# The last tile of a hybrid decoder's tile stage: operations reordered on VectorE, ScalarE and TensorE

**Profile.** The page is one execution under the profiler, slowest core; times in us unless marked ns, Lnnn a source line. Parts: engine busy times, 40 slices in busy tenths (PEclk is TensorE's granted clock), DMA queues, the critical chain, the costliest instruction groups (busy, mean ns, idle before and its releaser), DMA issues. The chain is left out here.

```text
span 1911.6 us, 36012 instructions
## 1 busy us (share of the span) xinstructions
PE 1855.1 (97%) x13682; PEld 1555.8 (81%) x13682; DVE 1289.6 (67%) x2197; ACT 715.7 (37%) x1421; POOL 672.5 (35%) x548
## 2 busy tenths in 40 slices
PE   7999999899799999999999899999999999999999
PEld 5997888666587777777777687999999999877776
DVE  5655677777457567656766665968888888555565
ACT  5544444454344444444445222223223233211110
POOL 4663323100146233332334333444545545222221
PEclk9999999899999999999999999999999999999999
DMA  5675221843201244322321312122322322333222
GB/s 188 203 219 157 78 106 62 192 104 104 75 14 23 57 150 104 84 61 60 98 67 35 144 67 78 58 76 70 91 77 67 98 70 70 119 137 139 94 95 98
DMA packets 206261, 186.01 MB, mean 97 GB/s; under 512 B 64409, under 2 KB 179986, under 8 KB 205962
## 3 DMA queue, kind: packets, MB, share of 16 engines
q1 hardware_dynamic: 204906, 182.63, 31.3%
q0 software_dynamic: 144, 1.08, 0.3%
q10 hardware_dynamic: 1040, 0.00, 0.0%
HBM read 139.77 MB, written 43.93 MB: 96 GB/s over the span
## 5 line engine op out<-in xcount | busy, mean ns | idle before, releaser
L2299 POOL TENSOR_TENSOR s_b_latT<-s_b_latT_hi,s_b_latT_lo 128x1024 f32<-128x1024 f32 x64 | 153.8, 2403 | 327.4 <-DVE s_b_latT_lo L2371 327.4
L2398 DVE TENSOR_REDUCE s_b_ssq<-s_b_ksq 128x8 f32<-128x512 f32 x256 | 172.3, 683 | 116.3 <-ACT s_b_ksq L2243 114.5
L2243 ACT ACTIVATE s_b_ksq<-sm_ps 128x512 f32<-128x512 f32 x256 | 152.9, 598 | 205.1 <-PE sm_ps L2491 167.4
L2491 PE MATMUL sm_ps<-s_b_wk_hi,s_b_latT_hi 128*128 128x512 f32 x512 | 207.2, 405 | 5.6 <-ACT s_b_ksq L2243 5.4
L2491 PE MATMUL sm_ps<-s_b_wk_hi,s_b_latT_lo 128*128 128x512 f32 x512 | 200.6, 392 | 0.0
L2491 PE MATMUL sm_ps<-s_b_wk_lo,s_b_latT_hi 128*128 128x512 f32 x512 | 200.1, 391 | 0.0
L3420 DVE TENSOR_TENSOR f_y<-sm_ps,f_y 128x1024 f32<-128x1024 f32 x80 | 97.6, 1223 | 99.5 <-PE sm_ps L3612 99.2
L3612 PE MATMUL sm_ps<-f_wd_hi,f_hid_hi 128*128 128x512 f32 x352 | 140.7, 400 | 0.6 <-DVE f_s L3390 0.6
L3612 PE MATMUL sm_ps<-f_wd_lo,f_hid_hi 128*128 128x512 f32 x352 | 140.6, 399 | 0.0
L3612 PE MATMUL sm_ps<-f_wd_hi,f_hid_lo 128*128 128x512 f32 x352 | 139.2, 395 | 0.0
L3517 PE MATMUL sm_ps<-f_t_hi,f_s_hi 128*128 128x256 f32 (+1 forms) x456 | 129.7, 284 | 0.0
(11 more groups left out here) (483 smaller groups left out, 5081.0 us busy)
## 6 DMA issues: line engine op xcount, KB each, us to landing
p_latn<-in_cache_kv_latent SPq DMA_DIRECT2D x256, 128.0 KB, 2.0
f_hid_raw<-s_hid SPq DMA_DIRECT2D x11, 1032.0 KB, 4.9
f_wd_raw<-in_w_down SPq DMA_DIRECT2D x11, 1024.0 KB
f_a_raw<-in_w_gate SPq DMA_DIRECT2D x21, 512.0 KB, 3.9
f_a_raw<-in_w_up SPq DMA_DIRECT2D x21, 512.0 KB, 4.9
s_hid<-f_ea SPq DMA_DIRECT2D x44, 128.0 KB, 1.7
t_w_raw<-in_w_in SPq DMA_DIRECT2D x8, 640.0 KB, 6.8
t_seg<-s_acs SPq DMA_DIRECT2D x9, 512.0 KB, 5.1
```

Source lines behind the costliest of these rows:

```text
L2243: out(act.activation(ksq[j % 2][:, :], ps[:, 3 + j % 2, :], ACT.Square, scale=QK ** -0.5), "sq_done")
L2299: out(pool.tensor_tensor(out=flat(latT), in0=flat(latT_hi).bitcast(F32), in1=flat(latT_lo).bitcast(F32), op=ALU.add), "sum_done")
L2398: out(dve.tensor_reduce(ssq[p][:, GP * g + j, :], by_head(ksq[j % 2][:, :], NOPE), AXX, ALU.add), "red_done")
L2491: ins = pe.matmul(ps[:, 3 + j % 2, :], l[g % 2][:, c, j, :], w[:, c, :], start=(c == 0 and l is latT_hi and w is wk_hi), stop=(c == 1 and ...
```

**Starting point.**

| | before |
|---|---|
| median of 3 runs | 1913.43 us (1913.05 to 1914.89) |
| profiled execution, its own time | 1913.33 us |
| profiled execution, span | 1911.6 us |
| mean granted TensorE clock | 0.988 |
| TensorE busy | 1855.1 us (97%) |
| VectorE busy | 1289.6 us (67%) |
| ScalarE busy | 715.7 us (37%) |
| GpSimd busy | 672.5 us (35%) |

**Task.**

```python
def ssd_branch(z, xpad, dt_raw, h0, segments, ...):
    xa = silu(causal_conv(xpad, conv_w, conv_b))     # 4 taps
    xs, Bm, Cm = split(xa)
    ...                                              # per chunk, in ssd_scan:
    seg = acs[:, :, :, None, :] - acs[:, :, None, :, :]
    Lmat = exp(where(causal, seg, -inf))
    scores = einsum('bcihn,bcjhn->bcijh', Ch, Bh) * Lmat * dtc
    y_diag = einsum('bcijh,bcjhp->bcihp', scores, xf)
    states = einsum('bcjhn,bcjh,bcjhp->bchpn', Bh, decay * dtc, xf)
    h = h * chunk_decay + states                     # carried from chunk to chunk
    y_off = einsum('bcihn,bchpn,bcih->bcihp', Ch, h_in, exp(acs))
    y = y_diag + y_off + d_skip * xs
    y = y * silu(z)
    yg = y * rsqrt(mean(y * y) + EPS)                # per group

def block_causal_attention(q, k, v):                 # blocks of 128 queries
    s = where(causal, q @ k.T * ATTN_SCALE, -inf)
    return softmax(s) @ v
```

**Patch.** For the last tile alone: on VectorE its segments come ahead of its convolution, the outputs of the tile before are cut into four pieces that stand around the conv gate, the mask comes ahead of the output gate and of the scaling, and the maximum of attention unit 0 comes ahead of the z gate and the y norm. On ScalarE the exp of the segments comes ahead of the copy of z and of the tanh. On TensorE the state product of the tile before stands between the turns of xs and the turn of B, where it stood ahead of both.

```diff
--- before.py
+++ after.py
@@ -805,12 +805,18 @@
             copy_xs(t)
             if t == LAST:
                 square_y(t - 1)
-            if t < LAST:
+            if t < LAST - 1:
                 keep_raw(t + 1)
                 first_tap(t + 1)
                 tanh_conv(t + 1)
                 copy_z(t + 1)
                 exp_seg(t + 1)
+            if t == LAST - 1:
+                keep_raw(LAST)
+                first_tap(LAST)
+                exp_seg(LAST)
+                copy_z(LAST)
+                tanh_conv(LAST)
         act.preload_act_table_set("natural_log_exp_and_others")
 
         def last_state():
@@ -820,7 +826,7 @@
 
         return (lambda: square_y(LAST)), last_state
 
-    def vector(dve):
+    def vector(dve, first_maximum):
         def norm_x(t):
             R = rows(t)
             dve.wait_ge(S["x_rstd"], t + 1)
@@ -976,16 +982,31 @@
             out(ins, "seg_done")
 
         def outputs(t):
+            outputs_of_state(t)
+            outputs_of_chunk(t)
+            skip_outputs(t)
+            gate_outputs(t)
+
+        def outputs_of_state(t):
             C = chunk(t)
             dve.wait_ge(S["yo_ready"], FROM["yo_ready"] + t + 1)
             after(dve, "y_normed", t)
             out(dve.tensor_tensor(out=by_head(y[0:C, :], SP_), in0=by_head(ps[0:C, 5, :], SP_),
                                   in1=bc(dts[0:C, EACS, t, :], SP_, 2), op=ALU.mult), "yo_taken")
+
+        def outputs_of_chunk(t):
+            C = chunk(t)
             dve.wait_ge(S["yo_taken"], FROM["yo_taken"] + t + 1)
             out(dve.tensor_tensor(out=y[0:C, :], in0=y[0:C, :], in1=ps[0:C, yd_bank(t), :], op=ALU.add), "yd_taken")
+
+        def skip_outputs(t):
+            C = chunk(t)
             dve.wait_ge(S["yd_taken"], FROM["yd_taken"] + t + 1)
             dve.wait_ge(S["dx_ready"], t + 1)
             dve_steps(dve, dve.tensor_tensor(out=y[0:C, :], in0=y[0:C, :], in1=dx[0:C, :], op=ALU.add))
+
+        def gate_outputs(t):
+            C = chunk(t)
             dve.wait_ge(S["z_silu"], FROM["z_silu"] + t + 1)
             out(dve.tensor_tensor(out=y[0:C, :], in0=y[0:C, :], in1=z[t % 2][0:C, :], op=ALU.mult), "y_done")
 
@@ -1080,23 +1101,32 @@
         convolve_first()
         silu_conv(0)
         segments(0)
-        for t in range(NT + 1):
+        for t in range(LAST):
             if t >= 1:
                 outputs(t - 1)
-            if 1 <= t < LAST:
                 silu_z(t)
                 norm_y(t - 1)
                 carry(t - 1)
             scaled(t)
             masked(t)
-            if t == LAST:
-                carry(t - 1)
-                silu_z(t)
-                norm_y(t - 1)
-            if t < LAST:
+            if t < LAST - 1:
                 convolve(t + 1)
                 segments(t + 1)
                 silu_conv(t + 1)
+        segments(LAST)
+        convolve(LAST)
+        outputs_of_state(LAST - 1)
+        silu_conv(LAST)
+        outputs_of_chunk(LAST - 1)
+        skip_outputs(LAST - 1)
+        masked(LAST)
+        gate_outputs(LAST - 1)
+        scaled(LAST)
+        carry(LAST - 1)
+        first_maximum()
+        silu_z(LAST)
+        norm_y(LAST - 1)
+
         def last_norm():
             norm_y(LAST)
             dve.wait_ge(S["y_normed"], LAST + 1)
@@ -1250,11 +1280,14 @@
             pe.wait_ge(S[taken], FROM[taken] + t + 1)
             product(ps[:, st_bank(t), :], [bn[0:C, 0:P]], [xw[0:C, :]], "st_ready")
 
-        def turn_conv(t):
+        def turn_xs(t):
             R = rows(t)
             pe.wait_ge(S["conv_silu"], FROM["conv_silu"] + t + 1)
             pe.wait_ge(S["z_tanh"], FROM["z_tanh"] + t + 1)
             turn([ps[0:R, 2, n * P:(n + 1) * P] for n in range(4)], [conv[:, n, 0:R] for n in range(4)], "xs_ready")
+
+        def turn_b(t):
+            R = rows(t)
             after(pe, "yo_taken", t)
             nb = 2 if t == 0 else 1
             if t == 0:
@@ -1329,9 +1362,12 @@
         for t in range(NT + 1):
             if t < LAST:
                 project_xbc(t + 1)
-            if t >= 1:
+            if 1 <= t < LAST:
                 state_in(t - 1)
-            turn_conv(t)
+            turn_xs(t)
+            if t == LAST:
+                state_in(t - 1)
+            turn_b(t)
             if t < LAST:
                 turn_xbc(t + 1)
             outer(t)
@@ -1716,8 +1752,11 @@
             dve.wait_ge(o_ready, outputs_before(n) + 1)
             dve.tensor_scalar(atail[:, u, :], ps[:, O_BANK, 0:VD], l, None, ALU.mult).then_inc(att_done, 1)
 
-        last_outputs, last_carry, last_norm = tiles.vector(dve)
-        dve.wait_ge(consts, 4)
+        def first_maximum():
+            dve.wait_ge(consts, 4)
+            maximum(0)
+
+        last_outputs, last_carry, last_norm = tiles.vector(dve, first_maximum)
         for n in range(K + BACK):
             if n == 1:
                 last_outputs()
@@ -1731,7 +1770,7 @@
                 finish_tail(n - 3)
             if n - BACK in ending:
                 finish(ending[n - BACK])
-            if n < K:
+            if 0 < n < K:
                 maximum(n)
             if n - 2 in tails:
                 copy_last(n - 2)
```

**Estimate beforehand.** The last tile's chain was taken to bound the time; 1.5 us gained at the low clock or 3.1 us at the high one, equally likely, after the 0.5 us charge, sum to 2.3 us: 1911.1 us, range 1908.9 to 1913.2.

**Outcome.** The kernel needs nearly the same time, 0.21% more.

The changed kernel is slower by about 0.2%. Its median is 1918.39 us over 20 runs (1914.20 to 1922.31) against 1913.32 us over 20 runs of the kernel before (1911.03 to 1917.77); the ratio is 1.0021 with a 95% interval of 1.0014 to 1.0028, which is 4.0 us of 1913.3 (2.7 to 5.4 us). The profiled execution took 1920.19 us, its span is 1918.5 us. That one execution is 1.8 us above its median, so the 6.9 us between the two spans is more than the change costs: 1.9 us of them lie ahead of TensorE's z projection of the last tile, where nothing was moved, 3.6 us between there and the end of the attention's last maximum, and 1.4 us behind.

What follows compares the result with a forecast made beforehand.

Steps and rivals of the forecast that it cites:

- the segments move into the idle stretch before the convolution: Last tile, VectorE: the eight segment subtractions (1.65 us) fill 2.30 us of idle time, freeing the conv gate from them.
- TensorE resumes about 2.0 us earlier: Last tile: conv gate ends near 337.4 us, the four turns no longer wait for the output addition; TensorE idled until 339.41 us.
- a shorter idle time may keep TensorE's clock at 2.4 GHz: Last tile, before the mask: mask 3.6 us earlier if the clock stays high, 2.0 us at 1.2 GHz; equally likely.
- Net I charge about 0.5 us: VectorE, mask to second maximum: gate (0.69 us) and scaling (about 0.7 us) added, 0.9 us idle and some slowing dropped.
- some slowing beside GpSimd: VectorE, mask to second maximum: slowing beside GpSimd that was expected to drop out, given no size.
- Advancing the first maximum only reorders it: VectorE, 14.4 us chain from mask to second maximum: the earlier first maximum changes only its order.
- The strongest way to the other side: VectorE work beside GpSimd's decay product slows: convolution about 1.0 us later, gate and scaling add 1.4 us, clock falls: about 1914.5 us.
- segments doubled would delay the convolution by about 1.0 us: Last tile, VectorE: the segments taking twice as long beside GpSimd's decay product would start the convolution about 1.0 us later.

**Why the prediction was wrong.**

The forecast was 1911.1 us, 2.3 us faster; the kernel became 4.0 us slower by the ratio of 1.0021, just beyond the 0.2% above which the forecast saw a chance of 0.06. The main cause is that two groups of VectorE operations of the last tile were put in places where they cost. The segments were put beside GpSimd's products, where they went from 1.65 to 5.36 us and held up all that follows. The output gate and the scaling were put behind the mask, ahead of all that the attention waits for; there the scaling, beside GpSimd again, went from 0.69 to 1.76 us, and TensorE's scan outputs came later. With the segments moved up by two operations, away from GpSimd's products, the kernel took 1914.19 us (ratio 0.9997 to before, where the change has 1.0021); with gate and scaling put ahead of the mask alone, 1914.71 us (ratio 1.0003); with both, 1910.09 us (ratio 0.9981). So what is left of the change is worth 3.6 us, more than was forecast for all of it; which of its parts (the split turns, the early first maximum, the early exp) brings how much was not run.

**The step that failed first: "the segments move into the idle stretch before the convolution".** The stretch of 2.30 us, 328.20 to 330.50 us, was idle on VectorE, but not on GpSimd, whose decay product of tile 7 fills it in the kernel before (start us, duration us, engine, line, operation [idle before <-releaser]):

```profile
328.35 2.55 POOL L496 TENSOR_TENSOR t_seg<-t_seg,t_cbm 128x512 f32<-128x512 f32 x2 [4.82 <-DVE t_cbm L1026]
```

GpSimd's weighting and skip product follow right behind it. In narrow windows of the changed kernel's timeline single subtractions are seen beside all of these:

```profile
331.59 1.30 POOL L496 TENSOR_TENSOR t_seg<-t_seg,t_cbm 128x512 f32<-128x512 f32 x1
331.63 1.33 DVE L981 TENSOR_SCALAR t_seg<-t_seg,t_dts 128x128 f32<-128x128 f32 x1
...
332.84 1.04 POOL L504 TENSOR_TENSOR t_xw<-t_xdt,t_dts 128x512 f32<-128x512 f32 x1
...
332.89 1.08 DVE L981 TENSOR_SCALAR t_seg<-t_seg,t_dts 128x128 f32<-128x128 f32 x1
...
333.84 1.04 POOL L508 TENSOR_TENSOR t_dx<-t_xs,t_d_skip 128x512 f32<-128x512 f32 x1
333.89 1.08 DVE L981 TENSOR_SCALAR t_seg<-t_seg,t_dts 128x128 f32<-128x128 f32 x1
```

A subtraction that takes 0.28 us by itself begins just behind a product of GpSimd and ends just behind it: 1.33 us from 331.63 beside 1.30 us from 331.59, then 1.08 us beside 1.04 us, twice. Four of the eight lasted 1.08 to 1.33 us, and the convolution had to wait for the last one. It started 2.90 us later than before, and the conv gate 2.29 us later, where the prediction had its end 0.5 us sooner: its sum put the slowing of the segments at nothing, and named it only as a way to the other side. With the segments (and their exp) alone moved, all else as before, the kernel lost 2.5 us (0.8 to 4.0). The convolution itself is not slowed: 5.02 us before, beside GpSimd's products, 5.00 us in the changed kernel behind them.

The Trainium skill, in "SBUF — State Buffer", section "Who interferes with whom", says that VectorE in a 2-port mode contends with GpSimd for a pair of memory ports that the two share, and that "Whoever issues first gets the shared pair for the whole instruction; the other fully blocks". The trace agrees: the four subtractions do not share, each ends about 0.08 us behind the GpSimd instruction that began before it; in which mode they ran no run shows. The same section of the Trainium skill says that a VectorE instruction with two inputs in SBUF contends with a GpSimd instruction that reads SBUF; the scaling (two tensors in SBUF, beside the decay product) agrees with 1.76 against 0.69 us.

**"TensorE resumes about 2.0 us earlier" and the mask moves by as much: right, with the segments out of GpSimd's way.** Counted from the start of TensorE's z projection of the last tile, the first turn came at 10.35 us when the segments were moved up (before, TensorE resumed at 12.33 us, with the state product), and the mask came 2.08 us sooner. In the changed kernel TensorE's first turn came at 13.21 us and the mask 0.65 us later than before.

**That a shorter idle time may keep TensorE's clock at 2.4 GHz, as likely as not: it did not, in any of the runs.** From about the first turn to the mask the granted clock was 0.50 to 0.56 in all of them. Windows of the changed kernel (from and to us, length, busy us of TensorE, its weight loads, VectorE, ScalarE and GpSimd with their instructions, granted clock, DMA share, GB/s):

```profile
338.00:342.10 4.10, 0.00 (x0) 0.00 (x0) 3.78 (x12) 0.81 (x1) 0.00 (x0) 0.68 1.18 240
342.10:346.70 4.60, 4.07 (x12) 2.43 (x13) 1.34 (x3) 0.77 (x2) 0.73 (x1) 0.55 1.19 244
346.70:352.30 5.60, 1.72 (x16) 1.55 (x15) 5.47 (x8) 2.19 (x5) 4.91 (x5) 1.00 1.20 230
352.30:358.50 6.20, 6.20 (x24) 5.53 (x25) 5.01 (x8) 2.90 (x16) 1.54 (x2) 0.56 1.16 248
```

TensorE idles 4.69 us ahead of the first turn, and its granted clock is 0.68 and then 0.55; it is back at 1.00 and falls again (0.56) after TensorE sat idle 3.88 us ahead of the scan outputs. With the segments moved up the idle time ahead of the first turn was 1.83 us, against 3.81 us before the change, and the clock fell all the same:

```profile
337.67 0.88 PE L1160 MATMUL t_ps<-r_turn,t_conv 128*128 128x128 f32 x4 [1.83 <-DVE t_conv L939]
```

**"Net I charge about 0.5 us" for the chain from the mask to the second maximum: it was 1.3 us.** The chain took 14.44 us before and 15.72 us in the changed kernel. Three rows of the kernel before show what it had: the scaling ahead of the mask, behind idle time; the scan outputs, at 20.48 us after the z projection's start; and the y norm.

```profile
343.36 0.69 DVE L1020 TENSOR_TENSOR t_xdt<-t_xs,t_dts 128x512 f32<-128x512 f32 x1 [2.64 <-ACT t_xs L572]
...
347.56 3.68 PE L1111 MATMUL t_ps<-t_xdt,t_seg 128*128 128x64 f32 x16
...
348.91 2.17 DVE L999 TENSOR_SCALAR t_ys<-t_y,t_sty 128x256 f32<-128x256 f32 x2 [0.86 <-POOL t_sty L429]
```

Three terms of the sum were off. Gate and scaling added 2.28 us, not 1.4: the prediction named the scaling's slowing beside GpSimd only for the other side. The waits for TensorE were put at nothing: the carried state waits behind gate and scaling, the scan outputs behind the state, and they start 2.86 us later than before; VectorE then stood idle 1.08 us for them and 0.34 us for the scores of unit 1, at the low clock. Against that the z gate and the y norm took 2.6 us less, of which 0.9 us of idle time were in the sum; "some slowing beside GpSimd" was named without a price. With gate and scaling ahead of the mask both fit into an idle stretch (1.84 us of it remained in front of the scaling), the mask did not move, the chain took 12.40 us, and the scan outputs and scores ran at a granted clock of 1.00. So the placement lost 3.3 us against its alternative, where the prediction saw about 1.4 us of added work.

**"Advancing the first maximum only reorders it": it did more.** The first maximum ended 0.80 us sooner, and the y norm, now behind it and clear of GpSimd's weighting and skip product, took 0.61 us where it had taken 2.17 us.

**The strongest way to the other side** was named with the right mechanism and too small a size: "segments doubled would delay the convolution by about 1.0 us", and they took 3.2 times as long (2.90 us of delay). Summed to the second maximum: +0.65 us at the mask and +1.28 us behind it, 1.93 us, where the prediction had -2.0 and +0.5 at the low clock. What of the measured 4.0 us is not in these 1.93 us is not located by an experiment; in the profiled execution 1.67 us were added in the last attention units, where the clock fell to 0.83 in one window of 10 us.

**What to carry to other kernels.**

An idle stretch of VectorE was free here only where GpSimd was idle too: look at GpSimd's row before moving VectorE work between SBUF tensors, and reckon that each instruction may be held up for as long as the GpSimd instruction beside it lasts (0.28 us became up to 1.33 us, 0.69 us became 1.76 us; the convolution, which adds into PSUM, kept its 5.0 us). Put operations whose inputs are ready early ahead of the one that waits, not behind it; behind it they delay everything that it releases. Two placements of the same instructions, two operations apart, differed here by 4.6 us by the ratios, and by 2.7 us at the second maximum.

**What the runs showed of the hardware.**

A VectorE subtraction of 128x128 went from 0.28 to at most 1.33 us beside GpSimd while GpSimd hardly slowed (2.65 us for two decay products beside the segments, 2.55 us before), and the added time is recorded as busy time of VectorE, with no idle time before it. Beside gate and scaling GpSimd slowed as well: 3.25 us for the two decay products of the last tile, 2.73 us before.

TensorE's granted clock fell to 0.50 (1.2 GHz) even where the engine had idled only 1.83 us: with the segments moved up it was 1.00 from 336.00 to 337.70 us, and 0.50 from 338.20 us on, TensorE having resumed at 337.67 us. With gate and scaling ahead of the mask the clock had come back before the scan outputs, which began behind an idle time of 1.66 us, and it stayed at 1.00.
